# Two PSUM buffers used by role instead of by turn in stick-breaking attention, and one VectorE step moved between sublayers

## The chip, the cores and the metric

The kernel runs on one core of one Trainium2 chip. The metric is the device time of one execution in microseconds (us). The engines of the core are TensorE (PE: matmul; PEld: its weight loads), VectorE (DVE), ScalarE (ACT), GpSimd (POOL) and SyncE (SP, which here only issues DMAs).

## The reference

Two small transformers of two layers each run one after the other on 256 tokens with a model width of 1024. Each layer has three sublayers: a SwiGLU feed-forward block, a token mixer, and another feed-forward block; each is wrapped in an RMS norm before it and one behind it, and its result is added to `x`. The mixers are retention (layer 1), multi-head latent attention (layer 2) and, in layers 3 and 4, stick-breaking attention beside a short convolution and a pooling branch. Stick-breaking attention is what the change touches:

```python
# 8 heads of 64, blocks of 128 queries
z = einsum('bhqd,bhkd->bhqk', q_blk, kh) * scale
log_keep = where(mask, log_sigmoid(-z), 0.0)          # mask: key strictly before query
between = cumsum(log_keep, axis=3, reverse=True) - log_keep
a = where(mask, exp(log_sigmoid(z) + between), 0.0)
out = einsum('bhqk,bhkd->bhqd', a, vh)
```

So the exponent is `z` plus a sum of `log_keep` over the keys from this one up to the query.

## The kernel before

The order of every engine's work is written out by hand, one program per engine, with counting semaphores between them. The weights come in as slots of 128 x 2048 values in a ring of three buffers (`raw`). ScalarE rounds a slot to `w_hi` (`high`, L882), VectorE computes the rest `w_lo = raw - w_hi` (`low`, L1219; `low_half`, L1225, does it in two halves), and TensorE multiplies in three passes: hi by hi, hi by lo, lo by hi (L409 to L411, L425 to L427, L488). The products of the activations are treated alike: `h_hi` and `h_lo`.

There are 12 sublayers `u`, and so 11 places between two of them. Each place has the same shape:

- TensorE ends a sublayer with `down_tail`, which writes the result for tokens 0 to 127 to `down[0]` (two banks of 512 columns), then that for tokens 128 to 255 to `down[1]`. Between the last two halves, (1, 0) and (1, 1), it transposes the new normalised tokens with `turn(p, 0)` (L528). Then `first_slots` begins the next sublayer: `high_passes` (L447, L448) of slot n0, `low_pass` (L456) of n0, `high_passes` of slot n1, `turn(p, 1)`, `low_pass` of n1. `high_passes` waits for `h_lo_done` before its first and its fifth k tile; the `low_pass` waits for `lo_ready` of its slot.
- ScalarE (`between`) copies the transposed tokens to `h_hi` (`pre_high`, L909, two halves), and then squares the two halves of `down[1]` (`post_half`, L921), which raises `post_sq`.
- VectorE (`between`) subtracts for `h_lo` (`pre_low`, L1258, two halves), multiplies the two halves of `down[1]` by the gain (`post_gained`, L1268, which waits for `post_sq`), does the first half of `w_lo` of n1 (L1225), adds to `x` (`post_add`, L1276), scales the tokens for the next transposes (`pre_scale`, L1243), does the second half of `w_lo` of n1 (L1225), and `h_lo` for the second 128 tokens.

In a stick-breaking sublayer the eight heads are four pairs `s`. The two heads of a pair lie in partitions 0 to 63 and 64 to 127 of `s_k` and `s_q`. All these operands are fp32, not fp32r, and such a matmul appears in the trace as two records. A pair goes through these steps, and gemm slots for the projections stand between them on TensorE:

- TensorE `pair_logits(s)`: z for both heads, 256 columns (L750) and 128 columns (L751) each, contracted over 64 rows, so these run on a tile of 64 rows and 128 columns of the array (`64*128` in the trace).
- ScalarE `pair_log(s)`: Abs, Exp and Ln of z (L1171, L1173, L1176); VectorE `pair_keep(s)`: `log_keep` (L1618, L1621), which raises `s_lk`.
- TensorE `pair_sums(s)`: the sums over keys as products with a triangle and with ones (L760 to L762, contracted over 128 rows, `128*128`), accumulated on top of z in the same bank. It raises `s_cs`.
- VectorE `pair_min(s)` (L1606) masks, ScalarE `pair_exp(s)` (L1159) exponentiates, TensorE `pair_out(s)` (L772, L773) multiplies by v.

Pair s uses the banks `mid[2 * (s % 2) + g]`, which is `down[s % 2]`; g is the head in the pair. `pair_logits(s)` waits for `s_min` of pair s - 2, and follows directly on `pair_sums(s - 1)` on TensorE.

Of the kernel before, what the change touches and what calls it, by code (L numbers as in the profile page):

```python
# [17 lines left out]
P = 128  # L18
S = 256
# [15 lines left out]
CAUSAL = 384  # L35
# [62 lines left out]
def build(nc, ins, out):  # L98
# [3 lines left out]
    with ctx:  # L102
# [80 lines left out]
        s_q, s_k = as_.take(4, S), as_.take(4, S)  # L183
# [4 lines left out]
        z_lk = as_.take(2, CAUSAL)  # L188
# [16 lines left out]
        down = [ps("down0", 1024), ps("down1", 1024)]  # L205
        bank6, bank7 = ps("bank6", 512), ps("bank7", 512)
        gemm_bank = [bank0, bank1]
        mid = [down[0][:, 0:512], down[0][:, 512:1024], down[1][:, 0:512], down[1][:, 512:1024]]
# [37 lines left out]
        s_cs, s_min, s_exp, s_out, s_hi, s_lo = (sem(n) for n in ("s_cs", "s_min", "s_exp", "s_out", "s_hi", "s_lo"))  # L246
# [16 lines left out]
        def wait(eng, s, value):  # L263

            if value > 0:
                eng.wait_ge(s, value)
# [128 lines left out]
        def _(pe):  # L395
            mm, tr = nc.tensor.matmul, nc.tensor.transpose
# [225 lines left out]
            for u, kind in enumerate(SUBLAYERS):  # L622
                b = first_slot[u]
                if kind == "ffn":
# [16 lines left out]
                    for j in range(2):  # L641
                        for t in range(T):
                            last = tr(bank6[:, j * S + t * P:j * S + (t + 1) * P], act[:, t * SC + j * P:t * SC + (j + 1) * P], ident)
# [16 lines left out]
                if kind == "ret":  # L660
# [3 lines left out]
                    for j in range(2, N_RET):  # L664
# [4 lines left out]
                        for half in range(2):  # L669
                            if j < 3 or j >= 10:  # L670
                                last = rows_of(b + j, bank, half)
                            else:
                                last = cols_of(b + j, bank, tiles=(half,))
# [13 lines left out]
                elif kind == "mla":  # L687
# [4 lines left out]
                    for t in range(T):  # L692
                        for k in range(3):
                            bank, kk = (bank6, k) if k < 2 else (bank7, 0)
                            last = tr(bank[:, kk * S + t * P:kk * S + (t + 1) * P], c_nat[:, t, k * P:(k + 1) * P], ident)
# [4 lines left out]
                    for t in range(T):  # L700
                        for c in range(2):
                            last = gemm_rows_into(b + 3, mid[2 * t + c][:, 0:half], t, range(2), 2 * half, c * half, half, c_hi, c_lo)
# [4 lines left out]
                    for t in range(T):  # L707
                        for c in range(3):
# [3 lines left out]
                            last = gemm_rows_into(b + 4, bank[:, 0:third], t, (2,), 3 * third, c * third, third, c_hi, c_lo)  # L712
# [4 lines left out]
                    for i in range(6):  # L717
# [7 lines left out]
                        for g in range(2):  # L725
                            h = 2 * (i % 3) + g
                            for t in range(T):
                                last = tr(bank[0:QKW, g * S + t * P:g * S + (t + 1) * P], src[:, t, h * QKW:(h + 1) * QKW], ident)
# [11 lines left out]
                else:  # L740
                    c0 = 4 * sticks

                    def pair_logits(s):

                        wait(pe, s_min, c0 + s - 1)
                        for g in range(2):
                            o = 64 * g
                            k, q = s_k[o:o + 64, s, :], s_q[o:o + 64, s, :]
                            z = mid[2 * (s % 2) + g]
                            mm(z[:, 0:S], k[:, 0:P], q, start=True, stop=True)  # L750
                            last = mm(z[:, S:CAUSAL], k[:, P:S], q[:, P:S], start=False, stop=True, skip_group_check=True)  # L751
                        last.then_inc(s_z, 1)

                    def pair_sums(s):

                        pe.wait_ge(s_lk, c0 + s + 1)
                        tri, ones = cst("tri"), cst("ones")
                        for g in range(2):
                            lk, z = z_lk[:, g, :], mid[2 * (s % 2) + g]
                            mm(z[:, 0:S], tri, lk[:, 0:S], start=False, stop=True, skip_group_check=True)  # L760
                            mm(z[:, P:S], ones, lk[:, S:CAUSAL], start=False, stop=True, skip_group_check=True)
                            last = mm(z[:, S:CAUSAL], tri, lk[:, S:CAUSAL], start=False, stop=True, skip_group_check=True)  # L762
                        last.then_inc(s_cs, 1)

                    def pair_out(s):
# [83 lines left out]
        def _(sc):  # L849
# [169 lines left out]
            for u, kind in enumerate(SUBLAYERS):  # L1019
                b = first_slot[u]  # L1020
# [46 lines left out]
                else:  # L1067
# [77 lines left out]
                    else:  # L1145
                        c0 = 4 * sticks
# [18 lines left out]
                        def pair_log(s):  # L1165

                            sc.wait_ge(s_z, c0 + s + 1)
                            z = down[s % 2][:, :].rearrange("p (a b) -> p a b", a=2)[:, :, 0:CAUSAL]
                            if s:
                                sc.wait_ge(s_exp, c0 + s)  # L1170
                            act_fn(z_abs, z, ACT.Abs).then_inc(s_abs, 1)  # L1171
                            sc.wait_ge(s_abs, 3 * (c0 + s) + 1)
                            act_fn(z_abs, z_abs, ACT.Exp, scale=-1.0).then_inc(s_abs, 1)  # L1173
                            sc.wait_ge(s_abs, 3 * (c0 + s) + 2)
                            wait(sc, s_lk, c0 + s)
                            act_fn(z_ln, z_abs, ACT.Ln, bias=1.0).then_inc(s_abs, 1)  # L1176
# [34 lines left out]
        def _(ve):  # L1211
# [17 lines left out]
            def pre_scale(p, t):  # L1229

                ve.wait_ge(pre_in, 16 * (p + 1))
                if p == 0:
                    ve.wait_ge(pre_rs, 2 * p + t + 1)
                if p == 1:
                    ve.wait_ge(x_in, 16 * T)
                for c in range(2):
                    h = slice(c * 512, (c + 1) * 512)
                    wait(ve, turned, 4 * (p - 1) + 2 * t + c + 1)
                    if p == 0:
                        last = v.scalar_tensor_tensor(xn[:, t, h], mem_rows[:, t, h], stat[:, 4 + t:5 + t], post_gain[:, h], ALU.mult, ALU.mult)  # L1240
                    else:
                        wait(ve, x_new, 4 * (p - 2) + 2 * t + c + 1)
                        last = v.tensor_tensor(xn[:, t, h], x[:, t, h], pre_gain[:, h], ALU.mult)  # L1243
                    last.then_inc(pre_xn, 1)
# [8 lines left out]
            def pre_low(p, t):  # L1253
                hi, lo = (m_hi, m_lo) if p == 0 else (h_hi, h_lo)
                for c in range(2):
                    ve.wait_ge(h_hi_done, 4 * p + 2 * t + c + 1)
                    sl = (slice(None), slice(4 * c, 4 * c + 4), slice(t * P, (t + 1) * P))
                    v.tensor_tensor(lo[sl], (bank6, bank7)[c][:, :].rearrange("p (k t) -> p k t", k=4),  # L1258
                                    hi[sl].bitcast(f32), ALU.subtract).then_inc(h_lo_done, 1)

            def post_gained(u, t, c):

                ve.wait_ge(post_in, 16 * (u + 1))
                ve.wait_ge(post_sq, 4 * u + 2 * t + c + 1)
                if t == 1:
                    ve.wait_ge(x_new, 4 * u + c + 1)
                h = slice(c * 512, (c + 1) * 512)
                v.tensor_tensor(upd[:, h], down[t][:, h], post_gain[:, h], ALU.mult).then_inc(update, 1)  # L1268
# [9 lines left out]
            def between(u):  # L1278
                b = first_slot[u] + SLOTS_OF[SUBLAYERS[u]]
                if u + 1 < U:  # L1280
                    low(b)
                post_gained(u, 0, 0)
                post_gained(u, 0, 1)
                post_add(u, 0)
                if u + 1 == U:
                    post_gained(u, 1, 0)
                    post_gained(u, 1, 1)
                    post_add(u, 1)
                    return
                pre_scale(u + 2, 0)  # L1290
                pre_low(u + 2, 0)
                post_gained(u, 1, 0)
                post_gained(u, 1, 1)
                low_half(b + 1, 0)
                post_add(u, 1)
                pre_scale(u + 2, 1)
                low_half(b + 1, 1)
                pre_low(u + 2, 1)
                low(b + 2)
                if SUBLAYERS[u + 1] != "mla":  # L1300
                    diag(u + 1)
# [73 lines left out]
            for u, kind in enumerate(SUBLAYERS):  # L1375
                b = first_slot[u]
# [69 lines left out]
                else:  # L1446
# [131 lines left out]
                    else:  # L1578
# [22 lines left out]
                        def pair_min(s):  # L1601

                            ve.wait_ge(s_cs, c0 + s + 1)
                            cs = down[s % 2][:, :].rearrange("p (a b) -> p a b", a=2)
                            for g in range(2):
                                last = v.scalar_tensor_tensor(z_abs[:, g, :], cs[:, g, 0:CAUSAL], 0.0, cst("addmask"), ALU.min, ALU.add)  # L1606
                            last.then_inc(s_min, 1)
# [5 lines left out]
                        def pair_keep(s):  # L1613

                            ve.wait_ge(s_abs, 3 * (c0 + s) + 3)
                            z = down[s % 2][:, :].rearrange("p (a b) -> p a b", a=2)
                            for g in range(2):
                                last = v.scalar_tensor_tensor(z_ln[:, g, :], z[:, g, 0:CAUSAL], 0.0, z_ln[:, g, :], ALU.max, ALU.add)  # L1618
                            link(last)
                            for g in range(2):  # L1620
                                last = v.tensor_tensor(z_lk[:, g, :], z_ln[:, g, :], cst("negmask"), ALU.mult)  # L1621
                            last.then_inc(s_lk, 1)
# [173 lines left out]
```

## Time and profile before

| what | value |
|---|---|
| time, median of 3 runs | 1989.6 us (1989.47 to 1989.69) |
| the profiled execution's own time | 1989.47 us |
| its span, first to last instruction | 1987.7 us |
| PE busy | 1949.2 us, 98% |
| DVE busy | 1205.6 us, 61% |
| ACT busy | 945.3 us, 48% |
| granted TensorE clock, mean | 0.999 |
| DMA, mean | 179 GB/s |

A PE row of the trace gives the start of a record and a duration whose end is modelled; records overlap, so what a matmul costs is read from the distance between the starts of two rows. A row with x4 merges four records. A value in brackets is the idle time of that engine ahead of the row, with what ended it.

### The profile page before, as it was taken

How to read it: one execution, taken by the hardware profiler on the slowest of the kernel's cores; microseconds unless marked ns; L12 is line 12 of the kernel's file. 1: busy time of each engine (PE TensorE's matmuls, PEld its weight loads, DVE VectorE, ACT ScalarE, POOL GpSimd, SP SyncE). 2: the span in 40 equal slices, each digit the busy share in tenths (PEclk: the TensorE clock that was granted, in tenths of full speed). 3: DMA queues.
4: the chain of work that ended last, by engine and by line, in shares of the span. 5: the costliest groups of instructions: out<-in, count | busy, mean ns of one | idle time of the engine just before them, and what ended most of it. 6: DMA issues, size and time to landing. Idle time of an engine off the chain costs nothing.

```text
span 1987.7 us, 33291 instructions
## 1 busy us (share of the span) xinstructions
PE 1949.2 (98%) x13704; PEld 1816.3 (91%) x13704; DVE 1205.6 (61%) x1194; ACT 945.3 (48%) x1035; POOL 155.6 (8%) x149
## 2 busy tenths in 40 slices
PE   7999999999999998999999999999999999999998
PEld 7999899999999997799999999989999999989998
DVE  4755656655665566665575556675556556666555
ACT  5433654533444456544454345753435344655433
POOL 3500122100000000100010001210001000200000
PEclk9999999999999999999999999999999999999999
DMA  8555544555555543365555555355555555535552
GB/s 297 201 181 189 180 160 146 194 172 187 190 193 188 190 146 133 117 201 190 181 189 181 189 191 191 128 190 191 180 182 196 183 190 183 194 129 185 181 182 102
DMA packets 262268, 356.34 MB, mean 179 GB/s; under 512 B 9008, under 2 KB 230576, under 8 KB 262192
## 3 DMA queue, kind: packets, MB, share of 16 engines
q1 hardware_dynamic: 258592, 342.15, 52.4%
q0 software_dynamic: 3600, 13.11, 1.8%
q8 instruction: 55, 0.90, 0.2%
q14 instruction: 21, 0.17, 0.0%
HBM read 354.19 MB, written 1.05 MB: 179 GB/s over the span
## 4 chain that ended last, share of the span: by engine, by line
PE 79%; ACT 4%; DVE 3%; issue 2%; POOL 0%; DVEq 0%; POOLq 0%; ACTq 0%
PE down L488 24%; PE bank L409 16%; PE bank L411 16%; PE bank L410 16%; PE bank L456 2%; DVE w_lo L1225 1%; ACT w_hi L882 1%; PE bank L448 1%; PE bank L447 1%; ACT h_hi L909 1%; DVE xn L1243 0%; DVE x L1276 0%; ACT junk L921 0%; PE bank L427 0%; PE bank L426 0%
## 5 line engine op out<-in xcount | busy, mean ns | idle before, releaser
L1219 DVE TENSOR_TENSOR w_lo<-raw,w_hi 128x2048 fp32r<-128x2048 f32 x311 | 712.7, 2294 | 412.1 <-ACT w_hi L882 412.1
L882 ACT ACTIVATE w_hi<-raw 128x2048 fp32r<-128x2048 f32 x322 | 615.5, 1912 | 490.8 <-PE down L488 249.9
L409 PE MATMUL bank<-h_hi,w_hi 128*128 128x256 f32 x2944 | 836.4, 284 | 0.0
L411 PE MATMUL bank<-h_hi,w_lo 128*128 128x256 f32 x2944 | 833.1, 283 | 0.0
L410 PE MATMUL bank<-h_lo,w_hi 128*128 128x256 f32 x2944 | 833.0, 283 | 0.0
L409 PEld LDWEIGHTS bank<-h_hi,w_hi 128*128 128x128 f32 x2944 | 564.7, 192 | 6.7 <-issue 2.9
L410 PEld LDWEIGHTS bank<-h_lo,w_hi 128*128 128x128 f32 x2944 | 564.7, 192 | 2.8
L411 PEld LDWEIGHTS bank<-h_hi,w_lo 128*128 128x128 f32 x2944 | 564.7, 192 | 0.0
L488 PE MATMUL down<-w_hi,m_hi 128*128 128x512 f32 x832 | 267.4, 393 | 0.7 <-DVE m_lo L1402 0.7
L488 PE MATMUL down<-w_lo,m_hi 128*128 128x512 f32 x832 | 264.7, 390 | 0.0
L488 PE MATMUL down<-w_hi,m_lo 128*128 128x512 f32 x832 | 264.4, 390 | 0.0
L1030 ACT ACTIVATE m_hi<-big 128x512 fp32r<-128x512 f32 x80 | 50.4, 630 | 322.6 <-DVE big L1398 322.6
L488 PEld LDWEIGHTS down<-w_hi,m_lo 128*128 128x128 f32 x832 | 156.2, 188 | 33.3
L488 PEld LDWEIGHTS down<-w_lo,m_hi 128*128 128x128 f32 x832 | 156.2, 188 | 33.1
L488 PEld LDWEIGHTS down<-w_hi,m_hi 128*128 128x128 f32 x832 | 150.7, 189 | 27.9 <-issue 2.2
L1688 POOL TENSOR_TENSOR stat<-stat,const 128x1 f32<-128x1 f32 x24 | 13.2, 552 | 1475.4 <-ACT stat L864 1475.4
L1398 DVE TENSOR_TENSOR big<-bank,big 128x512 f32<-128x512 f32 x80 | 55.3, 691 | 103.3 <-PE bank L411 103.0
L447 PE MATMUL bank<-w_hi,h_hi 128*128 128x256 f32 x384 | 94.2, 283 | 0.2
L448 PE MATMUL bank<-w_hi,h_lo 128*128 128x256 f32 x384 | 94.1, 283 | 0.0
L1402 DVE TENSOR_TENSOR m_lo<-big,m_hi 128x512 fp32r<-128x512 f32 x80 | 55.3, 691 | 50.2 <-ACT m_hi L1030 50.2
L1385 DVE TENSOR_TENSOR big<-bank,row_scale 128x512 f32<-128x512 f32 x80 | 55.3, 691 | 40.7 <-PE bank L411 40.2
L447 PEld LDWEIGHTS bank<-w_hi,h_hi 128*128 128x128 f32 x384 | 73.4, 191 | 1.0 <-issue 0.5
(214 smaller groups left out, 1442.8 us busy)
## 6 DMA issues: line engine op xcount, KB each, us to landing
raw<-in_ffn_w_gu SPq DMA_DIRECT2D x88, 1024.0 KB, 5.1
raw<-in_ffn_w_down SPq DMA_DIRECT2D x88, 1024.0 KB, 4.9
raw<-in_ffn_w_gate SPq DMA_DIRECT2D x44, 1024.0 KB, 5.3
raw<-in_ffn_w_up SPq DMA_DIRECT2D x44, 1024.0 KB, 5.3
raw<-in_w_in SPq DMA_DIRECT2D x20, 1024.0 KB, 5.1
raw<-in_ret_w_in SPq DMA_DIRECT2D x13, 1024.0 KB, 5.3
raw<-in_w_o SPq DMA_DIRECT2D x8, 1024.0 KB, 5.1
raw<-in_w_out SPq DMA_DIRECT2D x8, 1024.0 KB, 4.9
```

Of the source, the lines that this page charges most:

```text
L409: mm(o, w_hi[:, r, c:c + P], hi[:, k, :], start=(k == 0), stop=False)
L410: mm(o, w_hi[:, r, c:c + P], lo[:, k, :], start=False, stop=False)
L411: last = mm(o, w_lo[:, r, c:c + P], hi[:, k, :], start=False, stop=(k == KD - 1))
L447: mm(o, hi[:, k, ts], w_hi[:, n % RING, c:c + SC], start=(k == 0), stop=False)
L448: mm(o, lo[:, k, ts], w_hi[:, n % RING, c:c + SC], start=False, stop=False)
L488: last = mm(down[t][:, c * 512:(c + 1) * 512], a[:, k0 + j, ts], w[:, r, j * D + c * 512:j * D + (c + 1) * 512], start=(first and j == 0 a ...
L882: act_fn(w_hi[:, r, :], raw[:, r, :], ACT.Copy).then_inc(hi_ready, 1)
L1030: act_fn(m_hi[:, k0:k0 + 2, :], act.rearrange("p (a b) -> p a b", a=2), ACT.Copy).then_inc(act_hi_done, 1)
L1219: v.tensor_tensor(w_lo[:, r, :], raw[:, r, :], w_hi[:, r, :].bitcast(f32), ALU.subtract).then_inc(lo_ready, 1)
L1385: v.tensor_tensor(silu_g.rearrange("p (a b) -> p a b", a=2), bank0[:, :].rearrange("p (a b) -> p a b", a=2), row_scale[:, :].unsqueeze(1). ...
L1398: v.tensor_tensor(act, bank1[:, :], silu_g, ALU.mult).then_inc(prod_done, 1)
L1402: v.tensor_tensor(m_lo[:, k0:k0 + 2, :], act.rearrange("p (a b) -> p a b", a=2), m_hi[:, k0:k0 + 2, :].bitcast(f32), ALU.subtract).then_in ...
```

## The change

It has two parts.

First, in stick-breaking attention the two PSUM buffers no longer alternate between pairs. `down[0]` (`mid[0:2]`) always holds the logits that ScalarE and VectorE read for `log_keep`; `down[1]` (`mid[2:4]`) always holds the sums. Since z is then not in the bank of the sums, `pair_sums` computes the two logit products of each head again, ahead of the product that is accumulated on each. The wait for `s_min` goes from `pair_logits(s)` (for pair s - 2) to `pair_sums(s)` (for pair s - 1).

Second, in VectorE's part of `between`, `post_gained(u, 1, 0)` stands ahead of `pre_low(u + 2, 0)` instead of behind it.

```diff
-                    def pair_logits(s):
-
-                        wait(pe, s_min, c0 + s - 1)
+                    def logits(s, banks, start, stop):
+
                         for g in range(2):
                             o = 64 * g
                             k, q = s_k[o:o + 64, s, :], s_q[o:o + 64, s, :]
-                            z = mid[2 * (s % 2) + g]
-                            mm(z[:, 0:S], k[:, 0:P], q, start=True, stop=True)
-                            last = mm(z[:, S:CAUSAL], k[:, P:S], q[:, P:S], start=False, stop=True, skip_group_check=True)
+                            yield g, 0, mm(banks[g][:, 0:S], k[:, 0:P], q, start=start, stop=stop)
+                            yield g, 1, mm(banks[g][:, S:CAUSAL], k[:, P:S], q[:, P:S], start=start, stop=stop)
+
+                    def pair_logits(s):
+                        for _, _, last in logits(s, mid[0:2], True, True):
+                            pass
                         last.then_inc(s_z, 1)
 
                     def pair_sums(s):
 
                         pe.wait_ge(s_lk, c0 + s + 1)
+                        wait(pe, s_min, c0 + s)
                         tri, ones = cst("tri"), cst("ones")
                         for g in range(2):
-                            lk, z = z_lk[:, g, :], mid[2 * (s % 2) + g]
-                            mm(z[:, 0:S], tri, lk[:, 0:S], start=False, stop=True, skip_group_check=True)
-                            mm(z[:, P:S], ones, lk[:, S:CAUSAL], start=False, stop=True, skip_group_check=True)
-                            last = mm(z[:, S:CAUSAL], tri, lk[:, S:CAUSAL], start=False, stop=True, skip_group_check=True)
+                            o = 64 * g
+                            k, q = s_k[o:o + 64, s, :], s_q[o:o + 64, s, :]
+                            lk = z_lk[:, g, :]
+                            first, second = mid[2 + g][:, 0:S], mid[2 + g][:, S:CAUSAL]
+                            mm(first, k[:, 0:P], q, start=True, stop=False)
+                            mm(first, tri, lk[:, 0:S], start=False, stop=False)
+                            mm(mid[2 + g][:, P:S], ones, lk[:, S:CAUSAL], start=False, stop=True)
+                            mm(second, k[:, P:S], q[:, P:S], start=True, stop=False)
+                            last = mm(second, tri, lk[:, S:CAUSAL], start=False, stop=True)
                         last.then_inc(s_cs, 1)
...
                         def pair_log(s):
...
-                            z = down[s % 2][:, :].rearrange("p (a b) -> p a b", a=2)[:, :, 0:CAUSAL]
+                            z = down[0][:, :].rearrange("p (a b) -> p a b", a=2)[:, :, 0:CAUSAL]
...
                 pre_scale(u + 2, 0)
+                post_gained(u, 1, 0)
                 pre_low(u + 2, 0)
-                post_gained(u, 1, 0)
                 post_gained(u, 1, 1)
...
                         def pair_min(s):
...
-                            cs = down[s % 2][:, :].rearrange("p (a b) -> p a b", a=2)
+                            cs = down[1][:, :].rearrange("p (a b) -> p a b", a=2)
...
                         def pair_keep(s):
...
-                            z = down[s % 2][:, :].rearrange("p (a b) -> p a b", a=2)
+                            z = down[0][:, :].rearrange("p (a b) -> p a b", a=2)
```

On TensorE, the sums of pair 0 and the logits of pair 1, before (`down0` and `down1` are the two buffers; `big` holds q, k and `log_keep`; `const` holds the triangle and the ones):

```order
L760 MATMUL down0<-big,const 128x256 [waits s_lk]
L761 MATMUL down0<-big,const 128x128
L762 MATMUL down0<-big,const 128x128
L760 MATMUL down0<-big,const 128x256
L761 MATMUL down0<-big,const 128x128
L762 MATMUL down0<-big,const 128x128
L750 MATMUL down1<-big 128x256
L751 MATMUL down1<-big 128x128
L750 MATMUL down1<-big 128x256
L751 MATMUL down1<-big 128x128
```

and the sums of pair 0 of the changed kernel, in the same place (line numbers are those of the changed kernel; the four logit products of pair 1 follow as before):

```order
L766 MATMUL down1<-big 128x256 [waits s_lk]
L767 MATMUL down1<-big,const 128x256
L768 MATMUL down1<-big,const 128x128
L769 MATMUL down1<-big 128x128
L770 MATMUL down1<-big,const 128x128
L766 MATMUL down1<-big 128x256
L767 MATMUL down1<-big,const 128x256
L768 MATMUL down1<-big,const 128x128
L769 MATMUL down1<-big 128x128
L770 MATMUL down1<-big,const 128x128
```

L766 and L769, which read only `big`, are the added products: two for each head, each standing between products of 128 rows.

On VectorE, between two sublayers, before:

```order
L1243 TENSOR_TENSOR xn<-x,pre_gain 128x512 [waits x_new,turned]
L1258 TENSOR_TENSOR h_lo<-bank6,h_hi 128x4x128 [waits h_hi_done]
L1258 TENSOR_TENSOR h_lo<-bank7,h_hi 128x4x128 [waits h_hi_done]
L1268 TENSOR_TENSOR upd<-down1,post_gain 128x512 [waits x_new,post_sq,post_in] x2
L1225 TENSOR_TENSOR w_lo<-raw,w_hi 128x1024 [waits hi_ready]
```

and in the changed kernel:

```order
L1251 TENSOR_TENSOR xn<-x,pre_gain 128x512 [waits x_new,turned]
L1276 TENSOR_TENSOR upd<-down1,post_gain 128x512 [waits x_new,post_sq,post_in]
L1266 TENSOR_TENSOR h_lo<-bank6,h_hi 128x4x128 [waits h_hi_done]
L1266 TENSOR_TENSOR h_lo<-bank7,h_hi 128x4x128 [waits h_hi_done]
L1276 TENSOR_TENSOR upd<-down1,post_gain 128x512 [waits x_new,post_sq,post_in]
L1233 TENSOR_TENSOR w_lo<-raw,w_hi 128x1024 [waits hi_ready]
```

The first of the two gain multiplies, with its wait for `post_sq`, now stands ahead of both halves of `h_lo`.

## Rows read from the trace of the kernel before

**Rows 1.** The page: TensorE's busy time, and the chain's shares by engine.
```profile
PE 1949.2 (98%) x13704; PEld 1816.3 (91%) x13704; DVE 1205.6 (61%) x1194; ACT 945.3 (48%) x1035; POOL 155.6 (8%) x149
...
PE 79%; ACT 4%; DVE 3%; issue 2%; POOL 0%; DVEq 0%; POOLq 0%; ACTq 0%
```

**Rows 2.** TensorE's waits, whole span: releaser, us in total, times, longest.
```profile
PE bank L456 <- DVE w_lo L1225: 5.3, 11, 0.5
...
PE down L760 <- DVE big L1621: 1.8, 2, 0.9
```

**Rows 3.** Timeline, PE, first place between sublayers: start, us, row, [idle before].
```profile
233.99 0.28 PE L447 MATMUL bank<-w_hi,h_hi 128*128 128x256 f32 x1
...
238.66 0.28 PE L448 MATMUL bank<-w_hi,h_lo 128*128 128x256 f32 x1
238.90 1.26 PE L528 MATMUL bank<-const,xn 128*128 128x128 f32 x8
240.63 1.21 PE L456 MATMUL bank<-w_lo,h_hi 128*128 128x256 f32 x8 [0.48 <-DVE w_lo L1225]
```

**Rows 4.** Timeline, DVE, the same place.
```profile
232.96 1.29 DVE L1258 TENSOR_TENSOR h_lo<-bank,h_hi 128x512 fp32r<-128x512 f32 x2 [0.90 <-ACT h_hi L909]
234.16 0.68 DVE L1268 TENSOR_TENSOR upd<-down,post_gain 128x512 f32<-128x512 f32 x1
235.09 0.69 DVE L1268 TENSOR_TENSOR upd<-down,post_gain 128x512 f32<-128x512 f32 x1 [0.25 <-issue]
235.70 1.22 DVE L1225 TENSOR_TENSOR w_lo<-raw,w_hi 128x1024 fp32r<-128x1024 f32 x1
...
238.16 1.28 DVE L1243 TENSOR_TENSOR xn<-x,pre_gain 128x512 f32<-128x512 f32 x2
239.36 1.22 DVE L1225 TENSOR_TENSOR w_lo<-raw,w_hi 128x1024 fp32r<-128x1024 f32 x1
```

**Rows 5.** Timeline, ACT, the same place.
```profile
232.34 1.06 ACT L909 ACTIVATE h_hi<-bank 128x512 fp32r<-128x512 f32 x2
...
233.78 0.21 ACT L921 ACTIVATION_READ_ACCUMULATOR junk<-down 128x1 f32 x1
...
234.81 0.19 ACT L921 ACTIVATION_READ_ACCUMULATOR junk<-down 128x1 f32 x1
```

**Rows 6.** Timeline, PE, retention: two fp32 products of one head between gemm matmuls.
```profile
262.04 0.28 PE L410 MATMUL bank<-h_lo,w_hi 128*128 128x256 f32 x1
262.16 0.28 PE L411 MATMUL bank<-h_hi,w_lo 128*128 128x256 f32 x1
262.37 1.13 PE L538 MATMUL down<-mk_T,big 64*128 64x256 f32 x4
263.43 0.39 PE L409 MATMUL bank<-h_hi,w_hi 128*128 128x256 f32 x1
263.65 0.28 PE L410 MATMUL bank<-h_lo,w_hi 128*128 128x256 f32 x1
```

**Rows 7.** Timeline, PE, stick-breaking: sums of pair 0, logits of pair 1.
```profile
1249.37 0.59 PE L760 MATMUL down<-big,const 128*128 128x256 f32 x2
1249.80 0.38 PE L761 MATMUL down<-big,const 128*128 128x128 f32 x2
...
1250.25 0.60 PE L760 MATMUL down<-big,const 128*128 128x256 f32 x2
...
1251.22 0.71 PE L750 MATMUL down<-big 64*128 64x256 f32 x4
...
1252.08 0.39 PE L409 MATMUL bank<-h_hi,w_hi 128*128 128x256 f32 x1
1252.30 0.28 PE L410 MATMUL bank<-h_lo,w_hi 128*128 128x256 f32 x1
```

**Rows 8.** Timeline, DVE and ACT, behind the sums of pair 2.
```profile
1276.19 1.02 DVE L1606 SCALAR_TENSOR_TENSOR big<-down,const 128x384 f32<-128x384 f32 x2 [0.75 <-PE down L762]
...
1277.72 0.85 ACT L1159 ACTIVATE big<-big 128x768 f32<-128x768 f32 x1
```

## The prediction
> **What bounds the kernel now.** I read the page first. TensorE is busy for 98% of the span, and the chain that ended last runs through it for 79%; the next engine is at 61% [rows 1]. So time put on TensorE is paid in full unless it falls into one of its waits. The second view is the list of TensorE's waits, and it is short. Two entries matter here. In each of the 11 places between sublayers its L456 (the low pass of slot n1) waits for L1225, VectorE's second half of `w_lo`, 5.3 us in all and 0.5 at most. And L760, the sums of a pair, waits for `log_keep` twice, 0.9 us each [rows 2]. TensorE never waits for `h_lo` in the places between sublayers, and never for `s_min`. The third view is the timeline of one such place and of the pair steps, engine by engine [rows 3 to 8]. The granted clock is 0.999 of full speed over the span, so each duration holds at one clock.
>
> The sum goes against the profiled execution's own time, 1989.47 us (span 1987.7 and 1.8 around it). The median of the runs is 1989.6, so the two agree within 0.01%. I call 0.2%, about 4.0 us, what can be told from no change.
>
> **Part 1, the pairs: the wait that goes is worth nothing.** `pair_logits(s)` waited for the min of pair s - 2, and no such wait shows among TensorE's. The wait that comes, in `pair_sums(s)` for the min of pair s - 1, costs nothing either: VectorE runs `pair_min(s - 1)` ahead of `pair_keep(s)`, and `pair_sums(s)` waits for that one anyway. So the alternating buffers bound nothing, and giving each a role frees nothing.
>
> **Part 1, streaming.** What is added is two fp32 products for each head, one of 256 columns and one of 128. An fp32 product of 256 columns takes 0.43 us (L760 at 1249.37, L761 at 1249.80), and a head's three products (256, 128, 128 columns) take 0.88 (1249.37 to 1250.25), which leaves 0.22 for one of 128 columns [rows 7]. Contracting over 64 rows instead of 128 saves nothing: the four records of L538, two such products of one head, stand 1.06 apart from the next row (262.37 to 263.43), that is 2 x 0.43 and 0.20 more [rows 6]. Where both heads' logits stand together, as in `pair_logits`, they take 0.86 for both (1251.22 to 1252.08), not 2 x 0.65, so the two 64-row tiles work side by side [rows 7]. In the new `pair_sums` this is lost, since the second head's products stand behind the first head's 128-row products. So a head costs 0.43 + 0.22 = 0.65 us, and 2 stick sublayers x 4 pairs x 2 heads = 16 heads cost **10.4 us**.
>
> **Part 1, changes of tile form.** Each added product sits between 128-row products, so the form changes before it and behind it. The price stands in the retention part: L411 to L538 is 0.21 us where the pitch of such matmuls is 0.12, then 0.20 is left of the 1.06 as worked out above, and L409 to L410 behind it is 0.22 instead of 0.12 [rows 6]. That is 0.09 + 0.20 + 0.10 = 0.39 for one way there and back, about 0.20 for a change. The stick part repeats it: 0.86 for 0.65 of streaming, and 0.22 from L409 to L410 again [rows 7]. A head now has four changes (into L766, out of it, into L769, out of it). For a pair that is 8. For the last pair it is 7, as the step ahead of it runs on yet another form and the first change was there before: 2 x (3 x 8 + 7) = 62, times 0.20 = **12.4 us**. The bounds are 0 (the next load runs beside the product before it, as between gemm matmuls) and twice this. I take 0.20 because both nearest rows have it.
>
> The Trainium skill ("TensorEngine Tiling (Array Packing)", Key Properties) says that a change of tiling mode drains TensorE while a change of tile within a mode does not. By that rule all 62 changes are paid. The trace agrees, with 0.39 us there and back in rows 6.
>
> **Part 1, what comes back.** The two waits of 0.9 us are those of the sums of pair 3. Their chain is: sums of pair 2 end, min (L1606 at 1276.19, waiting for TensorE), exp (L1159 at 1277.72), Abs, Exp and Ln of pair 3, `pair_keep(3)`. Min ends about 1277.2 and exp starts 0.5 later, held by a slot's rounding and a table load that hang on an earlier TensorE step [rows 8]. TensorE is 2.9 us later behind the longer sums (2 x (0.65 + 4 x 0.20)), the exp only 2.9 - 0.5 = 2.4. So each wait shrinks by 0.5: **-1.0 us**. Everything else in the pair steps hangs on TensorE and moves with it. Part 1 is 10.4 + 12.4 - 1.0 = **21.8 us**, with 9.4 and 34 as its ends.
>
> **Part 2, the moved multiply.** In the first place between sublayers VectorE is idle for 0.90 us until `h_hi` is there, then does both halves of `h_lo` from 232.96, then the multiply at 234.16 [rows 4]. The multiply needs `post_sq`. ScalarE squares only behind both halves of `h_hi` and has the first sum read out at 233.78 + 0.21 = 233.99 [rows 5]. The second multiply started 0.09 behind its own read-out (235.00, 235.09), so the moved one starts at 234.08, a mere 0.08 sooner than before, and the idle time ahead of it grows to about 2.0 us [rows 4, 5]. Queued behind it are both halves of `h_lo`. The pitch of these operations is 0.60, so `h_lo` starts at 234.69 and its first half is there at 235.4. TensorE started the high passes at 233.99 [rows 3], so it now waits **1.43 us** there, on a wait that did not exist.
>
> VectorE's own chain slips less, because its 0.25 us of idle time ahead of the second multiply is filled: that multiply goes from 235.09 to 235.89, the first half of `w_lo` from 235.70 to 236.50, and so do the tokens (238.16) and the second half of `w_lo` (239.36), each by 0.80 [rows 4]. On TensorE the high passes of n1 end at 240.21 instead of 238.78. The tokens for `turn(p, 1)` are ready at 239.70, so the transposes start at 240.21 and take 1.25, to 241.46. `w_lo` is ready at 240.63 + 0.80 = 241.43 [rows 3]. The low pass thus starts at 241.46 instead of 240.63: the old wait of 0.48 and a gap of 0.12 swallow part of the 1.43, and **0.83 us** is left. Every engine behind hangs on this, so nothing gives it back. I looked at two more places, and the DVE and ACT rows repeat within 0.02 us; 11 x 0.83 = **9.1 us**. The bounds are 0 (if the wait on the square costs nothing) and 11 x 1.43 = 15.7 (if the old wait stays in full beside the new).
>
> **Sum.** 1989.5 + 21.8 + 9.1 = **2020.4 us**, 1.6% slower.
>
> **The rivals.**
>
> A. The changes of form cost nothing and only streaming is paid: 2020.4 - 12.4 = 2008.0 us. For it: in gemm runs the loads of 0.19 us hide completely behind a pitch of 0.12. Against it: rows 6 and 7, each a change where a pitch is lost. Chance 0.13. The Trainium skill ("TensorE: Matmul & The Clock Gate", Step-by-step: what each phase is for) lets weight loads be pulled ahead of running matmuls where the row groups don't conflict. By that rule this rival would come out, but a 64-row product shares rows with each 128-row neighbour.
>
> B. The place between sublayers absorbs the late `h_lo`: 2011.3 us. It would need `h_lo` to have 1.4 us to spare. It has about 0.35 (ready at 233.6, used at 233.99) [rows 3, 4]. Chance 0.07.
>
> C. The new wait adds to the old one: 2020.4 + 11 x 0.60 = 2027.0 us. It needs VectorE's chain to slip by 1.43 as well, for instance if ScalarE's squares also came later. But ScalarE's order isn't changed. Chance 0.06.
>
> D. Faster. The multiply fills the idle 0.90 us ahead of `h_lo`, VectorE reaches the second half of `w_lo` sooner, and the 11 waits of 0.48 go: at most -5.3 us [rows 2]. It decides only if the square is read out before 232.2 instead of 233.99, and if the added products cost under 5.3. With those at nothing it gives 1984.2 us; with their streaming paid it is 1994.6 and already slower. Chance 0.03.
>
> E. No difference: the added products find cover that the trace doesn't show and the place is absorbed, about 1990 us. Chance 0.02.
>
> **How the numbers follow.** My forecast, 2020.4, has 0.69; its own range is 2013 to 2027, from 0.12 to 0.30 us for a change of form (-5 to +6) and 0.7 to 0.95 for a place (-1.5 to +1.3). The range for 8 in 10 reaches down to rival A and up to rival C: 2007 to 2028. Cases A, B, C and the forecast are all slower by more than 0.2%: 0.95. Within 0.2% is 0.02, faster 0.03.
>
> **What would show it.** In the trace after: TensorE's waits have a new entry, L447 or L448 (high passes) for `h_lo`, 11 times and about 1.4 us each, and the entry for L1225's line falls to almost nothing. VectorE's idle time ahead of the first multiply of `down[1]` is about 2.0 us. The sums of a pair take about 4.6 us instead of 1.76, with 0.43 + 0.2 from L766 to L767, and the logits behind them still take 0.86. The wait ahead of the sums of pair 3 is about 0.4. The prediction is wrong if L766 to L767 is 0.43 (rival A), if the high passes don't wait (B), or if L456 still waits 0.5 behind a high-pass wait of 1.4 (C).

## The result and the profile after

The changed kernel takes 2021.2 us (median of 4 runs, 2020.7 to 2021.6) against 1989.6 us before; the ratio is 1.0155, with a 95% interval of 1.0142 to 1.0168. That is 31.6 us more. The forecast was 2020.4 us, with a range of 2007 to 2028.

TensorE's waits over the whole span of the changed kernel (releaser, us in total, times, longest) answer to [rows 2]:

```profile
PE bank L447 <- DVE h_lo L1266: 15.4, 12, 1.4
...
PE down L766 <- DVE big L1629: 0.9, 2, 0.4
```

The first row is new: the high passes now wait for `h_lo`, 1.4 us at most. (Twelve are counted, since one wait at the start of the kernel goes under the same line.) The second is the wait ahead of the sums of pair 3, 0.4 instead of 0.9. The entry of [rows 2] for the second half of `w_lo` is gone from the list.

VectorE and TensorE in the first place between sublayers, changed kernel (timeline: start, us, row, [idle before]); everything stands about 0.20 us later here than in [rows 3, 4], because of a difference at the very start of the kernel:

```profile
234.27 0.69 DVE L1276 TENSOR_TENSOR upd<-down,post_gain 128x512 f32<-128x512 f32 x1 [2.02 <-issue]
234.88 1.28 DVE L1266 TENSOR_TENSOR h_lo<-bank,h_hi 128x512 fp32r<-128x512 f32 x2
236.07 0.68 DVE L1276 TENSOR_TENSOR upd<-down,post_gain 128x512 f32<-128x512 f32 x1
236.67 1.22 DVE L1233 TENSOR_TENSOR w_lo<-raw,w_hi 128x1024 fp32r<-128x1024 f32 x1
...
235.71 0.36 PE L447 MATMUL bank<-w_hi,h_hi 128*128 128x256 f32 x1 [1.34 <-DVE h_lo L1266]
...
240.57 1.04 PE L528 MATMUL bank<-const,xn 128*128 128x128 f32 x8
241.61 1.10 PE L456 MATMUL bank<-w_lo,h_hi 128*128 128x256 f32 x7
```

VectorE sits idle for 2.02 us ahead of the moved multiply, with `h_lo` queued behind it. (`<-issue` means that the view names no releaser; that it is the square on ScalarE is shown below, with part 2 alone.) TensorE waits 1.34 us, then does its transposes and the low pass without a further wait.

The sums of pair 0 with the first logits of pair 1, TensorE's timeline, answer to [rows 7]:

```profile
1256.33 0.70 PE L766 MATMUL down<-big 64*128 64x256 f32 x2
1256.96 0.70 PE L767 MATMUL down<-big,const 128*128 128x256 f32 x2
1257.49 0.39 PE L768 MATMUL down<-big,const 128*128 128x128 f32 x2
1257.81 0.48 PE L769 MATMUL down<-big 64*128 64x128 f32 x2
1258.22 0.49 PE L770 MATMUL down<-big,const 128*128 128x128 f32 x2
1258.64 0.70 PE L766 MATMUL down<-big 64*128 64x256 f32 x2
...
1260.95 0.71 PE L748 MATMUL down<-big 64*128 64x256 f32 x4
```

From L766 to L767 it is 0.63 us, which is 0.43 for 256 columns and 0.20 for the change of form; from L769 to L770 it is 0.41, which is 0.22 and 0.19. That is half of what the changes cost. The other half stands around these two steps: L767 to L768 is 0.53 instead of 0.43, L768 to L769 is 0.32 instead of 0.22, and L770 to the next L766 is 0.42 instead of 0.22. So each added product costs about 0.10 ahead of it, 0.20 at its end and 0.10 in the product behind it, and the 0.20 "for a change" is the mean of a change there and a change back. A head takes 2.31 us (1256.33 to 1258.64) where it took 0.88: 1.43 more.

Where the 31.9 us between the two profiled executions (2021.38 less 1989.47) went can be read from one event that every place between sublayers has, the first tokens scaled on VectorE (L1243 before, L1251 after). Before, ahead of and behind the first stick sublayer:

```profile
1208.18 0.68 DVE L1243 TENSOR_TENSOR xn<-x,pre_gain 128x512 f32<-128x512 f32 x1
...
1308.06 0.68 DVE L1243 TENSOR_TENSOR xn<-x,pre_gain 128x512 f32<-128x512 f32 x1
```

and after:

```profile
1214.19 1.29 DVE L1251 TENSOR_TENSOR xn<-x,pre_gain 128x512 f32<-128x512 f32 x2
...
1325.71 0.69 DVE L1251 TENSOR_TENSOR xn<-x,pre_gain 128x512 f32<-128x512 f32 x1
```

The lag grows from 6.01 to 17.65 us, by 11.64, and one place is in that. Over sublayers in which only a place differs it grows by 0.85 to 0.87 each time (from 230.97 less 230.77 = 0.20, to 355.09 less 354.04 = 1.05, for one). So a stick sublayer costs 10.8 us (the second too), and the sum is 2 x 10.8 + 11 x 0.86 = 31.1. The remaining 0.8 are 0.2 at the start and 0.65 in the latent attention, which the last section explains.

### The profile page after: what moved, and what is told of

Its sections match the earlier page's. It is cut to its first block, busy times and chain, and to the rows that moved or that the text cites. A ratio compares the mean times of both kernels' runs of the same rounds, so it can differ in the third digit from the quotient of the medians.

```text
span 2019.6 us, 33423 instructions
## 1 busy us (share of the span) xinstructions
PE 1972.3 (98%) x13768; PEld 1828.3 (91%) x13768; DVE 1207.8 (60%) x1194; ACT 944.2 (47%) x1035; POOL 154.0 (8%) x149
## 3 DMA queue, kind: packets, MB, share of 16 engines
HBM read 354.19 MB, written 1.05 MB: 176 GB/s over the span
## 4 chain that ended last, share of the span: by engine, by line
PE 83%; ACT 3%; DVE 1%; issue 1%; POOL 0%; DVEq 0%; POOLq 0%; ACTq 0%
PE down L488 24%; PE bank L409 15%; PE bank L411 15%; PE bank L410 15%; PE bank L447 2%; PE bank L456 2%; PE bank L448 2%; ACT w_hi L890 1%; PE down L766 1%; PE down L767 0%; ACT h_hi L917 0%; ACT junk L929 0%; PE bank L528 0%; PE bank L554 0%; PE down L538 0%
## 5 line engine op out<-in xcount | busy, mean ns | idle before, releaser
L447 PE MATMUL bank<-w_hi,h_hi 128*128 128x256 f32 x384 | 95.8, 287 | 15.5 <-DVE h_lo L1266 15.4
L447 PEld LDWEIGHTS bank<-w_hi,h_hi 128*128 128x128 f32 x384 | 73.3, 191 | 20.5 <-issue 20.2
```

The costliest lines, as they stand in the source:

```text
L447: mm(o, hi[:, k, ts], w_hi[:, n % RING, c:c + SC], start=(k == 0), stop=False)
```

## The experiments

Each kernel was run 4 to 11 times, beside the kernel before on the same chip. The median of the kernel before was 1989.7 us beside the first four and 1990.1 beside the others.

**Part 2 alone.** The kernel before, with the moved line only:

```diff
                 pre_scale(u + 2, 0)
+                post_gained(u, 1, 0)
                 pre_low(u + 2, 0)
-                post_gained(u, 1, 0)
                 post_gained(u, 1, 1)
```

> The kernel before with only the moved multiply on VectorE (part 2); attention as before. My theory: TensorE waits 1.4 us for h_lo in each of the 11 places between sublayers, the old wait of 0.48 for the second half of w_lo goes, and each place costs 0.83 to 0.86 us net: 11 x 0.85 = 9.3, so 1989.6 + 9.3 = 1998.9 us, plus or minus 1. Rival C (new wait adds to the old): 11 x 1.43 = 15.7, 2005.3 us. Rival B (absorbed): 1989.6 us.

Measured: 1999.0 us, ratio 1.0049 (1.0036 to 1.0063), 9.3 us more. ScalarE's first read-out, VectorE and TensorE in the first place of this kernel:

```profile
233.82 0.20 ACT L921 ACTIVATION_READ_ACCUMULATOR junk<-down 128x1 f32 x1
...
234.11 0.69 DVE L1268 TENSOR_TENSOR upd<-down,post_gain 128x512 f32<-128x512 f32 x1 [2.01 <-issue]
234.72 1.28 DVE L1258 TENSOR_TENSOR h_lo<-bank,h_hi 128x512 fp32r<-128x512 f32 x2
...
235.54 0.35 PE L447 MATMUL bank<-w_hi,h_hi 128*128 128x256 f32 x1 [1.37 <-DVE h_lo L1258]
...
240.40 1.04 PE L528 MATMUL bank<-const,xn 128*128 128x128 f32 x8
241.44 0.74 PE L456 MATMUL bank<-w_lo,h_hi 128*128 128x256 f32 x4
...
241.67 1.29 DVE L1258 TENSOR_TENSOR h_lo<-bank,h_hi 128x512 fp32r<-128x512 f32 x2 [0.28 <-ACT h_hi L909]
...
242.51 0.36 PE L447 MATMUL bank<-w_hi,h_hi 128*128 128x256 f32 x1
```

The moved multiply starts 0.09 us behind the end of the read-out (234.02, 234.11), as the second multiply did in [rows 4, 5]. TensorE's wait is 1.37, but the low pass of n1 is only 0.81 later than in [rows 3] (241.44 less 240.63), and 0.04 of that is there ahead of the place already (the tokens are scaled at 230.81, before at 230.77). The new wait replaces the old one; it does not add to it. Rivals B and C fall. So 0.77 us is added up to the low pass. The rest of the 0.86 of a place comes right behind it: `h_lo` for the second 128 tokens now starts 0.28 us after VectorE is free, at 241.67 instead of 240.50, and the high passes behind the low pass get going late. The second L447 there starts at 242.82 instead of 241.92, which is 0.86 later without the 0.04.

**Part 1 alone.** The changed kernel with that line put back.

> The changed kernel with the moved multiply put back, so only the attention part (part 1). My theory: two sublayers at 10.8 to 10.9 us each, 1989.6 + 21.7 = 2011.3 us, plus or minus 1; the wait of L456 for the second half of w_lo is back, 11 times, 5.3 us in all. If the two parts were not additive (one hides behind the other), this run and the one with part 2 alone would sum to clearly more than 31.6 us.

Measured: 2009.9 us, ratio 1.0103 (1.0088 to 1.0119), 20.2 us more. With part 2's 9.3 that is 29.5, against 31.6 for both. The interval of each ratio is about 3 us to either side, so the parts are additive as far as these medians tell: the two alone don't sum to more than both together, so neither part hides behind the other. Its profiled execution took 2011.3, and in it the first stick sublayer costs 10.8 us, as in the changed kernel (table at the end of this section).

**Part 1, same places, other tile form.**

```diff
-                            mm(first, k[:, 0:P], q, start=True, stop=False)
+                            mm(first, s_k[:, s, 0:P], s_q[:, s, :], start=True, stop=False)
...
-                            mm(second, k[:, P:S], q[:, P:S], start=True, stop=False)
+                            mm(second, s_k[:, s, P:S], s_q[:, s, P:S], start=True, stop=False)
```

> Part 1 only, but the added products contract over all 128 partitions of q and k (both heads at once) instead of 64, in the same places and with the same columns; the values of the attention are therefore other ones. Nothing but the tile form differs from part 1 alone. My theory (a change of tile form costs 0.20 us, 62 of them): only streaming is left, 16 x 0.65 = 10.4, less about 1.0 that the waits ahead of the sums of pair 3 give back: 1989.6 + 9.4 = 1999.0 us, plus or minus 1. Rival (the 12.4 us lie in something else about interleaving the products: fp32 loads, or two writers alternating in one bank): as part 1 alone, 2011 us.

Measured: 1999.0 us, ratio 1.0047 (1.0033 to 1.0060). The same number of products with the same columns, in the same order, into the same banks, costs 9.3 us instead of 20.2. Its timeline, one head:

```profile
1249.39 0.59 PE L766 MATMUL down<-big 128*128 128x256 f32 x2
1249.83 0.59 PE L767 MATMUL down<-big,const 128*128 128x256 f32 x2
...
1250.48 0.39 PE L769 MATMUL down<-big 128*128 128x128 f32 x2
1250.70 0.39 PE L770 MATMUL down<-big,const 128*128 128x128 f32 x2
```

Here L766 to L767 is 0.44 and L769 to L770 is 0.22, where part 1 has 0.63 and 0.41. So the change of form is the cause of the 0.20, and not fp32 loads or two writers to one bank, which this kernel has too.

**Part 1, the same products in another order.** All four logit products of the pair first, then the six sums:

```diff
+                            mm(mid[2 + g][:, 0:S], k[:, 0:P], q, start=True, stop=True)
+                            mm(mid[2 + g][:, S:CAUSAL], k[:, P:S], q[:, P:S], start=False, stop=True, skip_group_check=True)
+                        for g in range(2):
+                            lk, z = z_lk[:, g, :], mid[2 + g]
+                            mm(z[:, 0:S], tri, lk[:, 0:S], start=False, stop=True, skip_group_check=True)
...
```

> Part 1 only, but in pair_sums the four logit products of both heads stand together ahead of the six sums, in the order of pair_logits; the same ten products in another order. My theory: the heads' products run side by side again (0.65 a pair instead of 1.30) and 14 changes of form are left instead of 62: 8 x 0.65 + 14 x 0.20 - 1.0 = 7.0, so 1996.6 us, plus or minus 1.2. Without a price for changes of form: 1989.6 + 5.2 - 1.0 = 1993.8 us. If order did not matter: 2011 us.

Measured: 1997.4 us, ratio 1.0044 (1.0031 to 1.0058), 7.7 us more than before where 7.0 were expected (2 x 3.55 = 7.1 by the table at the end of this section). Its timeline for pair 0:

```profile
1249.58 0.71 PE L764 MATMUL down<-big 64*128 64x256 f32 x4
1250.12 0.40 PE L765 MATMUL down<-big 64*128 64x128 f32 x4
1250.44 0.70 PE L768 MATMUL down<-big,const 128*128 128x256 f32 x2
```

The four logit products of both heads take 0.86 us (1249.58 to 1250.44), as in `pair_logits`. Ten products and 7.7 us in this order, the same ten products and 20.2 us in the order of the change: more than half of part 1 is the order.

**Part 2, with ScalarE's square earlier too.** In ScalarE's part of the place, the square of (1, 0) ahead of `h_hi`:

```diff
-                pre_high(u + 2, 0)
                 post_half(u, 1, 0)
+                pre_high(u + 2, 0)
```

> Part 2 alone, and on ScalarE the square of the half (1, 0) of the result stands ahead of both halves of h_hi instead of behind them, so that the moved multiply finds post_sq raised early. My theory (the cost of part 2 is the wait for that square, at the head of VectorE's queue): the multiply starts about 1 us sooner, h_lo is ready about 0.6 us later than in the kernel before, which the old wait of 0.48 and the gap of 0.12 on TensorE swallow, and VectorE's chain to the second half of w_lo is back where it was. 11 x 0.0 to 0.1: 1989.6 to 1990.7 us. Rival (the order on VectorE itself costs it, by the 0.6 us of the multiply ahead of h_lo): as part 2 alone, 1999.0 us.

Measured: 1989.2 us, ratio 0.9997 (0.9988 to 1.0006). The whole 9.3 us are gone while VectorE's order is that of part 2. TensorE's wait for `h_lo` in it:

```profile
PE bank L447 <- DVE h_lo L1258: 5.0, 11, 0.5
```

VectorE in the first place, 0.23 us late as a whole:

```profile
233.33 0.69 DVE L1268 TENSOR_TENSOR upd<-down,post_gain 128x512 f32<-128x512 f32 x1 [1.04 <-issue]
```

The multiply starts at 233.33 instead of 234.11. 5.0 us of waits in 11 places cost nothing, because the slack that the kernel before spent on its 5.3 us of waits for `w_lo` takes them up. So the cost of part 2 is the wait for the square at the head of VectorE's queue, not the multiply ahead of `h_lo`. (In this run `h_hi` comes about 0.8 us later too, behind the square, and that is covered as well.)

**A quarter of `w_lo` into the idle time.** If the chain on VectorE to the second half of `w_lo` is what ends a place, then work that is ready goes well into the 0.90 us in which VectorE waits for `h_hi`. From the kernel before:

```diff
                 pre_scale(u + 2, 0)
+                low_quarter(b + 1, 0)
                 pre_low(u + 2, 0)
                 post_gained(u, 1, 0)
                 post_gained(u, 1, 1)
-                low_half(b + 1, 0)
+                low_quarter(b + 1, 1)
```

> The kernel before, with the first half of w_lo of slot n1 cut in two quarters, the first of them moved ahead of both halves of h_lo, into the 0.90 us in which VectorE waits for h_hi. It is ready for it at 232.5 (w_hi of that slot ends at 232.4) and ends at 233.1, so h_lo is 0.15 us later, inside its 0.35 us to spare; the chain multiply, quarter, add, tokens, second half is 0.6 us shorter. Theory (in each place the last thing TensorE waits for is VectorE's chain to the second half of w_lo): the wait of 0.48 goes, 11 x 0.48 = 5.3, so 1984.3 us, plus or minus 0.8. Rival (another engine is just as late there): 1989.6 us.

Measured: 1984.2 us, ratio 0.9972 (0.9962 to 0.9983). It is faster than both kernels. VectorE and TensorE in the first place, about 0.15 us late against [rows 3, 4] as a whole:

```profile
232.62 0.69 DVE L1225 TENSOR_TENSOR w_lo<-raw,w_hi 128x512 fp32r<-128x512 f32 x1 [0.41 <-ACT w_hi L882]
233.23 1.28 DVE L1264 TENSOR_TENSOR h_lo<-bank,h_hi 128x512 fp32r<-128x512 f32 x2
...
240.25 1.22 PE L456 MATMUL bank<-w_lo,h_hi 128*128 128x256 f32 x8 [0.28 <-DVE w_lo L1231]
```

(`low_quarter` is a new helper, which does the subtraction for a quarter of a slot.) The low pass starts at 240.10 on the old scale, 0.53 sooner than in [rows 3], and 11 x 0.53 = 5.8. The wait that the row shows did not go, though I had expected it to; it only fell from 0.48 to 0.28. The rest came from the transposes: they start 0.12 sooner, and take 1.04 us instead of 1.26 when they don't wait for the second half of the tokens. So the time came out as expected (1984.3), but only 0.20 of the 0.53 is the term that I had put it down to.

**The whole first half of `w_lo` into the idle time.** The same, with the half uncut.

> The same with the whole first half of w_lo of n1 ahead of h_lo. Theory: h_lo is ready at 234.3 instead of 233.6, so TensorE waits 0.4 us for it, but VectorE's chain is 0.8 us shorter and the wait for w_lo goes; the low pass of n1 starts 0.2 us sooner. 11 x -0.23 = -2.5: 1987.1 us, plus or minus 1. If h_lo had no such trade, and waits of this place simply added: 1989.6 + 4.4 - 5.3 = 1988.7; if the late h_lo were paid in full and nothing came back: 1994 us.

Measured: 1987.4 us, ratio 0.9990 (0.9981 to 0.9999). The list of TensorE's waits has the trade in one row:

```profile
PE bank L447 <- DVE h_lo L1258: 3.3, 11, 0.3
```

VectorE in the first place, `h_lo` for the second 128 tokens, 0.35 us late as a whole:

```profile
240.93 1.29 DVE L1258 TENSOR_TENSOR h_lo<-bank,h_hi 128x512 fp32r<-128x512 f32 x2 [0.83 <-ACT h_hi L909]
```

It is 2.7 us faster by the medians, at the edge of what can be told. The larger piece fills the idle time, but makes `h_lo` late, and most of the gain goes, though not where I had put it. The low pass of n1 starts at 240.45, 0.53 sooner than before on the old scale and not 0.2. The loss comes behind it: with the high passes late, the second transposes and `h_hi` are late, VectorE waits 0.83 us for it, and the second L447 behind the low pass starts at 242.08, only 0.19 sooner than before (241.92). That the time fitted is in part luck.

**Part 1 with narrow products.** The added products cut to 16 columns:

```diff
-                            mm(first, k[:, 0:P], q, start=True, stop=False)
+                            mm(first[:, 0:16], k[:, 0:P], q[:, 0:16], start=True, stop=True)
...
```

> Part 1 alone with the added products cut to their first 16 columns; the sums overwrite them, so z is missing in the exponent and the attention has other values. The 62 changes of form stay. Theory: 12.4 for the changes. A product of 16 columns can't be cheaper than its two weight loads; the pitch of a 128-column record, 0.11, is the smallest the trace shows for a load and product, so 32 products x 0.22 = 7.0 at most. With the 1.0 given back: 1989.6 + 12.4 + 7.0 - 1.0 = 2008.0 us if loads bound them, 2002 us if columns alone count. If changes of form cost nothing, under 1996 us.

Measured: 2004.4 us, ratio 1.0072 (1.0057 to 1.0088), between my two numbers. One head in its timeline:

```profile
1249.70 0.39 PE L766 MATMUL down<-big 64*128 64x16 f32 x2
1250.02 0.70 PE L767 MATMUL down<-big,const 128*128 128x256 f32 x2
...
1250.87 0.39 PE L769 MATMUL down<-big 64*128 64x16 f32 x2
1251.19 0.49 PE L770 MATMUL down<-big,const 128*128 128x128 f32 x2
```

Each product with the change behind it takes 0.32 us. With 0.20 for the change, 0.12 is left for 16 columns, where I had put 0.22 as a bound and almost nothing as the other. So the two loads don't hold such a product to 0.22; with 0.12 the sum is 12.4 + 32 x 0.12 - 1.0 = 15.2 us, and by the table below it is 2 x 7.56 = 15.1. What matters is that taking away nearly all streamed columns took 5.6 us off part 1 (2009.9 to 2004.4), while taking away the changes of form took 11.0 off (to 1999.0).

The runs of one kernel scatter by up to 3.6 us (1996.0 to 1999.6 for the other order). The traces give the four forms of part 1 more closely, by the same event as in the result, the first tokens scaled ahead of and behind the first stick sublayer:

| kernel | ahead, us | behind, us | longer than before, us |
|---|---|---|---|
| before | 1208.18 | 1308.06 | |
| part 1 | 1208.42 | 1319.08 | 10.78 |
| narrow products | 1208.43 | 1315.87 | 7.56 |
| other tile form | 1208.21 | 1312.79 | 4.70 |
| other order | 1208.30 | 1311.73 | 3.55 |

For the two sublayers together, the changes of form are thus worth 12.2 us (10.78 less 4.70, twice), the columns beyond the first 16 are worth 6.4, and the order 14.5.

## Why the prediction was right, and where its steps were off

- **Streaming, 10.4 us: held.** With no changes of form, part 1 costs 9.3 us, against 10.4 - 1.0 = 9.4 expected; by the table it is 2 x 4.70.
- **Changes of form, 12.4 us (62 x 0.20): held in the trace, a bit less in the medians.** A head pays 1.43 us more where 0.65 + 4 x 0.20 = 1.45 was worked out. The medians of part 1 with and without the changes are 11.0 apart, their profiled executions 12.3 (2011.26 less 1998.96), their stick sublayers 12.2; the intervals hold all three. Rival A falls. The rule of the Trainium skill ("TensorEngine Tiling (Array Packing)", Key Properties), that a change of mode drains TensorE, agrees with the cost: between the same two products it is 0.63 us with a change and 0.44 without. The drain itself shows in no row.
- **What comes back, 1.0 us: held.** The waits ahead of the sums of pair 3 are 0.4 each instead of 0.9. The reason holds too. In [rows 8] the exp started about 0.5 us after the min had ended (1276.19 + 1.02); in the changed kernel the min runs from 1291.64 to 1292.66 and the exp follows at once, as the table load had ended long before:

```profile
1292.70 0.85 ACT L1167 ACTIVATE big<-big 128x768 f32<-128x768 f32 x1 [2.40 <-DVE big L1614]
```

- **No gain from the buffers' roles: held.** No wait for `s_min` shows before or after.
- **A place between sublayers, 0.83 us: 0.86 measured, but three terms in it were off and cancelled, which is luck.** VectorE's side came out within 0.03 us: worked out were 234.08, 234.69, 235.89 and 236.50, measured in part 2 alone 234.11, 234.72, 235.91 and 236.51. On TensorE the high passes start at 235.54 and not at 235.42, and the first product takes 0.20 to the next (235.54 to 235.74) where the pitch is 0.12; without the 0.04 that this kernel lags as a whole, their end is 0.15 later than worked out. The transposes behind them take 1.04 us, not 1.25, because they no longer wait for the second half of the tokens in their midst. Together these bring the low pass to 241.44, 0.77 later than before instead of 0.83. Behind it 0.09 comes on top, from `h_lo` of the second 128 tokens, where the prediction had nothing.
- **The sum.** Expected 21.8 + 9.1 = 30.9; measured by stages 21.6 + 9.5, with 0.8 more at the start and from the clock.
- **Rival D** needed the square read out before 232.2. The run with the square early has it at 233.24, so it does not meet that condition, and it gave no gain: VectorE's second multiply came only 0.12 sooner on the old scale (235.20), directly behind `h_lo` and 0.10 behind the second read-out. That the place had 5 us to give was right, but they lie in moving work that is ready early, as the quarter of `w_lo` is.

## What to carry to other kernels

Before a step is moved ahead on an in-order engine, look at what it waits for, not at how long it takes: this multiply of 0.6 us brought a wait that stretched VectorE's idle time from 0.9 to 2.0 us, ahead of everything queued behind it. The 0.9 us of the kernel before were worth a gain when a piece of work that was ready and no larger than the gap was put into them. On TensorE, keep products that use part of the rows together. Interleaved with full-row ones, each of them here paid for a change of form on both sides and lost the product that could run beside it, and the order alone made 7.7 us into 20.2.

## What the runs showed of the hardware

The granted clock falls for a few microseconds in the latent attention, and not at the same point in every execution. The kernel before in stretches of 4 us, and 2 us of the second one by themselves (us, PE busy, PEld, DVE, ACT, POOL, then granted clock, DMA share, GB/s):

```profile
756.00:760.00 4.00, 2.67 (x22) 2.23 (x20) 1.71 (x5) 2.87 (x5) 0.66 (x1) 1.00 0.62 254
760.00:764.00 4.00, 3.23 (x14) 3.23 (x15) 3.93 (x13) 1.74 (x1) 0.00 (x0) 0.62 0.01 3
...
762.00:764.00 2.00, 2.00 (x10) 2.00 (x10) 1.93 (x11) 0.00 (x0) 0.00 (x0) 0.50 0.02 6
```

and in the changed kernel, 20 us further on:

```profile
776.00:780.00 4.00, 2.07 (x9) 1.44 (x8) 3.96 (x5) 2.40 (x4) 0.00 (x0) 1.00 0.56 157
780.00:784.00 4.00, 3.24 (x10) 2.69 (x11) 2.25 (x9) 1.81 (x9) 0.00 (x0) 0.58 1.02 365
784.00:788.00 4.00, 4.00 (x14) 3.30 (x13) 2.03 (x7) 2.94 (x11) 0.00 (x0) 0.57 0.01 3
```

While it is down the clock is at 0.50 of full speed, the 1.2 GHz level. TensorE had been busy for 2.67 us of the 4 us before it in the kernel before, and for 2.07 of 4 in the changed kernel. From the mean clocks the low stretch lasts about 3 us before and about 7 us after. In the profile of the kernel with the half of `w_lo` moved, the stretch from 760 to 764 has a clock of 1.00 and 27 matmuls instead of 14; its clock does not fall in the latent attention.

Between the two kernels of this case this makes the 0.65 us that no step of the prediction had. The lag behind the kernel before grows by 1.51 us over the latent attention and its place, where 0.86 is the place. In the kernel with part 2 alone, whose clock is down for about 3 us there as in the kernel before, it grows by 0.87.

It is also a likely reason for the spread of the kernel before, 1988.0 to 1991.8 us over 24 runs. The mean granted clock of each run goes along with its time: the six runs at 1.000 took 1988.0 to 1989.4 us, the three at 0.997 took 1990.2 to 1991.8. Where in the kernel the clock fell is known of the profiled executions alone, so that it was this stretch was not shown.
